# GpSimd makes the low parts of the third and fourth weight chunk in four feed-forward stages

**Trace summary.** How to read it: one execution, slowest core, us unless ns; L and a number is a source line. 1 busy time by engine, 2 the same in 40 slices (tenths; PEclk the granted TensorE clock), 3 DMA queues, 4 the chain that set the end, 5 groups by cost and what they waited for, 6 DMA issues and landing times.

```text
span 1515.1 us, 22326 instructions
## 1 busy us (share of the span) xinstructions
PE 1482.7 (98%) x9258; PEld 1317.9 (87%) x9258; DVE 1177.7 (78%) x1394; ACT 819.8 (54%) x998; POOL 49.6 (3%) x40
## 2 busy tenths in 40 slices
PE   8999999899999999999999899999999999999998
PEld 6888889898888988888888888889888889988886
DVE  6988989689889778889667798888866566786654
ACT  6645354575553575444577665455645445565442
POOL 1000015200000000000000000000000000000000
PEclk9999999999999999999999999999999999999999
DMA  8988955279889559889534398897555555465551
GB/s 286 310 290 285 340 190 167 84 253 309 297 281 324 178 192 305 291 284 310 163 112 142 131 302 291 284 327 247 189 187 181 182 166 168 141 220 179 185 183 66
DMA packets 275972, 341.69 MB, mean 226 GB/s; under 512 B 6931, under 2 KB 256939, under 8 KB 275872
## 3 DMA queue, kind: packets, MB, share of 16 engines
q1 hardware_dynamic: 273904, 334.74, 66.8%
q0 software_dynamic: 1968, 5.54, 1.1%
HBM read 339.18 MB, written 2.63 MB: 226 GB/s over the span
## 4 chain that ended last, share of the span: by engine, by line
PE 87%; DVE 7%; ACT 4%; issue 1%; DMA 1%; DVEq 0%; SPq 0%; ACTq 0%
PE banks L1688 43%; PE banks L1689 22%; PE banks L1620 5%; PE banks L1622 5%; PE banks L1621 5%; DVE w_lo L990 1%; ACT w_hi L533 1%; DVE xn L1061 1%; DVE ada_acc L1108 1%; ACT xs L563 1%; DVE x_res L1134 1%; PE banks L1760 1%; ACT xn L552 1%; DVE xs L1009 1%; DMA ada<-in_ada_w 1%
## 5 line engine op out<-in xcount | busy, mean ns | idle before, releaser
L1688 PE MATMUL banks<-xs,w_hi 128*128 128x512 f32 x1952 | 687.4, 396 | 3.6 <-DVE w_lo L990 3.6
L990 DVE TENSOR_TENSOR w_lo<-raw,w_hi 128x2048 fp32r<-128x2048 f32 (+1 forms) x241 | 538.1, 2237 | 169.3 <-ACT w_hi L533 169.0
L533 ACT ACTIVATE w_hi<-raw 128x2048 fp32r<-128x2048 f32 (+1 forms) x249 | 464.3, 1868 | 217.7 <-PE banks L1689 182.8
L1689 PE MATMUL banks<-xs,w_lo 128*128 128x256 f32 x1952 | 547.9, 281 | 0.0
L1688 PEld LDWEIGHTS banks<-xs,w_hi 128*128 128x128 f32 x1952 | 368.4, 189 | 92.1 <-DVE w_lo L990 4.8
L1688 PE MATMUL banks<-g_pair,w_hi 128*128 128x512 f32 x1056 | 370.4, 393 | 0.0
L1689 PEld LDWEIGHTS banks<-xs,w_lo 128*128 128x128 f32 x1952 | 368.8, 189 | 0.0
L1689 PE MATMUL banks<-g_pair,w_lo 128*128 128x256 f32 x1056 | 294.7, 279 | 0.0
L1688 PEld LDWEIGHTS banks<-g_pair,w_hi 128*128 128x128 f32 x1056 | 197.9, 187 | 47.1
L1689 PEld LDWEIGHTS banks<-g_pair,w_lo 128*128 128x128 f32 x1056 | 197.9, 187 | 0.0
L1108 DVE SCALAR_TENSOR_TENSOR ada_acc<-ada,c_act,ada_acc 128x1152 f32<-128x1152 f32 x124 | 175.3, 1414 | 9.3 <-DMA ada<-in_ada_w 6.5
(11 more groups left out here) (302 smaller groups left out, 1696.0 us busy)
## 6 DMA issues: line engine op xcount, KB each, us to landing
ada<-in_ada_w SPq DMA_DIRECT2D x128, 576.0 KB, 6.5
raw<-in_ffn_wg SPq DMA_DIRECT2D x44, 1024.0 KB, 5.4
raw<-in_ffn_wu SPq DMA_DIRECT2D x44, 1024.0 KB, 5.4
raw<-in_ffn_w_in SPq DMA_DIRECT2D x43, 1024.0 KB, 6.3
raw<-in_ffn_wd SPq DMA_DIRECT2D x32, 1024.0 KB, 5.2
raw<-in_ffn_w_out SPq DMA_DIRECT2D x16, 1024.0 KB, 5.2
raw<-in_ffn_wd SPq DMA_DIRECT2D x16, 768.0 KB, 4.6
raw<-in_attn_w_qkv SPq DMA_DIRECT2D x12, 1024.0 KB, 5.3
```

The source lines that it names most:

```text
L533: act.activation(w_hi[:, s, 0:width(c)], raw[:, s, 0:width(c)], ACT.Copy).then_inc(hi_ready, 1)
L990: dve.tensor_tensor(w_lo[:, s, 0:width(c)], raw[:, s, 0:width(c)], w_hi[:, s, 0:width(c)].bitcast(F32), ALU.subtract).then_inc(lo_ready, 1)
L1688: pe.matmul(o, wh[:, k, m], pair, start=first, stop=False, skip_group_check=True)
L1689: return pe.matmul(o[:, 0:T], wl[:, k, m], pair[:, 0, :], start=False, stop=last, skip_group_check=True)
```

**Old kernel.**

- time, median of 3 (lowest to highest): 1517.85 us (1516.86 to 1518.26)
- the profiled execution's own span: 1515.1 us
- PE busy (TensorE matmuls): 1482.7 us, 98%
- PEld busy (TensorE weight loads, beside PE): 1317.9 us, 87%
- DVE busy (VectorE): 1177.7 us, 78%
- ACT busy (ScalarE): 819.8 us, 54%
- POOL busy (GpSimd): 49.6 us, 3%
- HBM traffic: 226 GB/s over the span
- mean granted TensorE clock: 0.998 of full

**Task.**

```python
D_MODEL, SEQ, D_FF = 1024, 256, 2816

def _swiglu(x, w_in, w_out):                       # first block, two of them
    gate, up = jnp.split(x @ w_in, 2, axis=-1)
    return (jax.nn.silu(gate) * up) @ w_out

def swiglu(h, wg, wu, wd):                         # second block, four of them
    return (jax.nn.silu(h @ wg) * (h @ wu)) @ wd

# each one, with the norm ahead of it
h = h + 0.5 * _swiglu(_rmsnorm(h, ffn1_norm[i]), ffn1_w_in[i], ffn1_w_out[i])
...
h = modulate(rms_norm(x, ln_ffn1[i]), sh1, sc1)
x = x + 0.5 * g1[:, None, :] * swiglu(h, ffn1_wg[i], ffn1_wu[i], ffn1_wd[i])
```

**Modification.** The set of chunks whose low part GpSimd makes grows by the third and fourth chunk of each of the stages 2, 7, 9 and 11, eight chunks of 128 x 2048 in all. VectorE's `split` passes over them. GpSimd's subtractions are placed among its DMA issues in the order of the stages, and the semaphore that a chunk's readers wait for, with its count, is worked out from its place in the list. The instruction is the same subtraction with the same operands.

```diff
--- before.py
+++ after.py
@@ -111,7 +111,7 @@
 TURN_BANKS = (6, 7, 0)
 
 
-POOLED = range(BASE[1] + 4, BASE[1] + 12)
+POOLED = tuple(range(BASE[1] + 4, BASE[1] + 12)) + tuple(BASE[n] + i for n in DEFER for i in (2, 3))
 
 
 COLS = {}
@@ -312,8 +312,8 @@
         def low_part(c):
 
             if c in POOLED:
-                return pool_lo_ready, c - POOLED[0] + 1
-            return lo_ready, c - (len(POOLED) if c > POOLED[-1] else 0)
+                return pool_lo_ready, POOLED.index(c) + 1
+            return lo_ready, c - sum(p < c for p in POOLED)
 
         def deferred(n):
 
@@ -497,13 +497,19 @@
                 pool.wait_ge(ev("score_zero"), par + 1)
             pool.wait_ge(x_ready, 8)
             pool.dma_start(skew, bias_rows.unsqueeze(1).to_broadcast([HA, P, SKEW])).then_inc(ev("skew_out"), 16)
-            for c in POOLED:
-                s = c % SLOTS
-                pool.wait_ge(hi_ready, c - 1)
-                pool.tensor_tensor(w_lo[:, s, :], raw[:, s, :], w_hi[:, s, :].bitcast(F32), ALU.subtract)\
-                    .then_inc(pool_lo_ready, 1)
+
+            def lows(n):
+                for c in POOLED:
+                    if BASE[n] <= c < BASE[n + 1]:
+                        s = c % SLOTS
+                        pool.wait_ge(hi_ready, c - 1)
+                        pool.tensor_tensor(w_lo[:, s, :], raw[:, s, :], w_hi[:, s, :].bitcast(F32), ALU.subtract)\
+                            .then_inc(pool_lo_ready, 1)
+
+            lows(1)
             pool.wait_ge(x_ready, 8 * 2)
             pool.dma_start(ub[:, 0:2, :], a["p"]).then_inc(ev("p_in"), 16)
+            lows(2)
 
             pool.wait_ge(ev("skew_out"), 16)
             pool.wait_ge(x_ready, 8 * 2)
@@ -512,12 +518,15 @@
                 src = bass.AP(skewed.tensor, P - 1 + at, [[SKEW - 1, P], [P * SKEW, HA], [1, n]])
                 pool.dma_start(bias_t[:, :, (P if n == T else 0):(P if n == T else 0) + n], src)\
                     .then_inc(ev("bias_in"), 16)
+            lows(7)
+            lows(9)
             pool.wait_ge(x_ready, 8 * 8)
             pool.dma_start(ln_rows[:, 0, :], a["sgu_ln_g_2"][0:1, :].to_broadcast([P, D])).then_inc(ev("sgu_in"), 16)
             pool.dma_start(ln_rows[:, 1, :], a["sgu_ln_b_2"][0:1, :].to_broadcast([P, D])).then_inc(ev("sgu_in"), 16)
             pool.dma_start(w_mix, a["w_mix"]).then_inc(ev("sgu_in"), 16)
             pool.dma_start(b_mix, a["sgu_b_s_2"].rearrange("a g t -> a (g t)").to_broadcast([2, KT * P]))\
                 .then_inc(ev("sgu_in"), 16)
+            lows(11)
 
 
         @block.scalar
@@ -983,7 +992,7 @@
 
             def split(c):
 
-                if c >= TOTAL:
+                if c >= TOTAL or c in POOLED:
                     return
                 s = c % SLOTS
                 dve.wait_ge(hi_ready, c - 1)
```

**Outcome.** New time over old: 1.0122, so slower.

The kernel became slower: 1536.24 us (median of 4, 1535.03 to 1536.58) against 1518.05 us before (1516.86 to 1519.02), ratio 1.0122, 95% interval 1.0110 to 1.0133. That is 18.2 us more, where 4 us less had been forecast. The spans of the two profiled executions differ by 1533.2 - 1515.1 = 18.1 us.

What follows compares the result with a forecast made beforehand. TensorE, busy 98% of the span, was taken to bound the kernel. Between 3.6 and 4.8 us of its standing would go, less a little for the SiLU: about 3.9 us, giving 1514.0 us, between 1512.6 and 1516.4.

Steps and rivals of the forecast that it cites:

- VectorE's operations keep their length beside GpSimd: Norm chain on VectorE: not slowed by GpSimd's subtractions, on the evidence of 684 ns for 128x512 in stage 1.
- The gain that was forecast: TensorE's waits for low parts in the four stages: between 3.6 and 4.8 us of standing goes, about 3.9 us.
- the limit that the prediction had named as the next one: Stage 2, fourth chunk: first SiLU is done by 332.51, so only about 1.0 us of the wait can go.
- GpSimd's timing: Stage 2: GpSimd ends the third and fourth low parts at about 325.8 and 330.4, margins of 1.4 and 2.2 us.
- The rival: GpSimd late with third chunk, or later load starving fifth or sixth, 1 to 2 us a stage: about 1522 us; slower 0.06.

**Why the prediction was wrong.**

**The main cause.** GpSimd's subtractions read SBUF, and while one of them runs, a VectorE instruction with two SBUF inputs stands until it ends. The first two norm products of each of the four stages (`xn = x * scale * rstd`, both tensors in SBUF) fell under them: the two took 6.33 to 6.43 us together in place of 0.87, the longer of them up to 4.77 us in place of 0.48. These products begin the chain that makes the normed activations, and the third weight chunk is the first that is multiplied with those. So TensorE stood 15.0 us longer ahead of it, 3.1 to 4.1 us in each stage. With VectorE keeping all low parts and GpSimd doing one idle subtraction of the same size at that place, the kernel took 1532.47 us; with GpSimd writing a constant for as long at the same place it took 1517.45 us, beside 1518.14 us before. The two runs differ in whether GpSimd reads. They also differ in one instruction of 3.60 us against two of 1.81 us, but with the fill both products were through before even the first of the two had ended.

The Trainium skill, "SBUF — State Buffer", section "Who interferes with whom", has this as a rule: a VectorE instruction with two SBUF inputs contends with a GpSimd instruction that reads SBUF, not with one that only writes it, and one with at most one SBUF input, outside its two-port modes, doesn't contend. The traces agree with it in all three cases: 4.77 us for the product from two SBUF tensors, 0.69 us as ever for the one that read PSUM, 0.87 us for two products beside the fill.

**The step that failed: "VectorE's operations keep their length beside GpSimd", so that the norm's chain would not slow down.** It rested on one row, a product from SBUF of 128x512 in stage 1 that took 684 ns. The row was right and proved nothing, since it never ran beside GpSimd. The timeline of the kernel before shows it, VectorE first and GpSimd below:

```profile
260.27 2.49 DVE L1380 TENSOR_TENSOR ada<-arena 128x512 f32<-128x512 f32 x4
```

```profile
253.75 4.62 POOL L503 TENSOR_TENSOR w_lo<-raw,w_hi 128x2048 fp32r<-128x2048 f32 x1 [1.49 <-ACT w_hi L533]
267.72 9.11 POOL L503 TENSOR_TENSOR w_lo<-raw,w_hi 128x2048 fp32r<-128x2048 f32 x2 [9.35 <-ACT w_hi L533]
```

The four products lie between 260.27 and 262.76, in the hole from 258.37 to 267.72. What VectorE does under the subtractions of stage 1 is of another kind, for instance the convolution's steps, which read one tensor from SBUF and one from PSUM:

```profile
220.02 11.51 DVE L1330 SCALAR_TENSOR_TENSOR banks<-arena,cols_sb,banks 128x226 f32<-128x226 f32 x31
```

31 of them in 11.51 us, 0.37 us each, across GpSimd's subtractions at 221.09 and 226.79. So stage 1 was a place where GpSimd's subtractions cost VectorE nothing to be seen, and the start of the four stages is one where they hold up the chain that TensorE waits for.

**The gain that was forecast came, in the main.** TensorE's wait of 3.6 us for the fourth chunk's low part is gone after the change; in one stage a wait of 1.5 us for the SiLU (`silu_g`) stands in its place, the limit that the prediction had named as the next one. GpSimd's timing was forecast rightly too: the two subtractions of stage 2 end at 330.09, against the 330.4 that I gave. So the step on what comes back held; what it left out is 22 us on the other side (18.2 us lost in place of 4 us won).

**The rival was named with the wrong cause.** The way to the slower side was said to be GpSimd late with the third chunk, or the later loads starving the fifth or sixth, at 1522 us. Neither was seen: with GpSimd making the third chunk's low part alone, TensorE waited for VectorE's fourth and the kernel took only 1522.09 us, and the stretch from the fourth chunk to the fifth was 0.4 us shorter in sum after the change than before; everything outside the stretch from a stage's first chunk to its fifth makes up 0.3 us of the 18.1. The profile does put 15.1 us of the weight loads' standing down to GpSimd's `w_lo`; the matmuls behind them waited for `xs` in the same moments, and a run in which no low part of those stages was GpSimd's lost 14.3 us.

**The clock was left out.** In stages 2, 7 and 11 the stand of 3.6 to 3.9 us ahead of the third chunk is followed by 3.4 us at a granted clock of 0.51, the lower level; in stage 9, after 3.0 us, the clock stays at 1.00. TensorE's busy time grew by 6.5 us for the same matmuls. The account, over the four stages: 15.0 us of standing ahead of the third chunk; 5.1 us of slower matmuls in it in stages 2, 7 and 11; 0.8 us in stage 9 at the full clock, where the matmuls of each k tile (an eighth of the width) start 0.79 us after those of the one before, as VectorE's products do; 1.5 us of the wait for the SiLU in stage 9; less 4.2 us for the wait for the fourth low part, with its restart, and 0.4 us later: 17.8 of the 18.1 us between the spans. The first and the last are read from the starts of the matmuls. The middle ones are worked out: a chunk at full clock takes 5.63 us from its start to the next one's, so of the 26.69 us from the third's start to the fourth's before, 4.2 are waits, and of the 29.88 after, 7.4 are the rest. How much of the 5.1 us is the clock's alone is open: as stage 9 shows, the pace of the activations would have cost part of it at the full clock too.

**The two halves together cost less than the whole.** With GpSimd making only the fourth chunk's low part the kernel took 1528.41 us, with only the third's 1522.09, and with both 1536.24, beside 1518.1 before: 10.3 and 4.0 us more against 18.2. Each subtraction costs by where the norm chain meets it. In stage 2 the chain is ready at 323.9 to 324.7. The third's subtraction alone ends 1.5 us later, the fourth's alone 3.6 us later, and the two back to back 6.2 us later. TensorE has the second chunk to work on meanwhile, which hides the first 1.3 to 1.5 us, and the lower clock comes on top in six of the seven stages where TensorE stood about 2 us or more.

**What to carry to other kernels.**

Before work goes to GpSimd, list the VectorE instructions that will run at the same moments and count their SBUF tensor inputs: in this kernel those with two stood until a GpSimd instruction that reads SBUF had ended, while those that read one tensor from SBUF and one from PSUM went on. A GpSimd instruction that takes 4.6 us is then a gap of up to 4.6 us in VectorE's chain, and it matters at the head of a chain that TensorE waits for. A row quoted as evidence that two engines don't disturb each other must be shown to overlap in time, and to have the operands of the instruction in question.

**What the runs showed of the hardware.**

- Between two back-to-back GpSimd subtractions VectorE got one instruction through: the first product of stage 2 reached ScalarE at 325.73, and the next was held until the second subtraction ended at 330.09. VectorE does not wait for GpSimd's queue to be empty, only for the instruction.
- GpSimd stood behind VectorE as well. With the fourth chunk's low part alone on GpSimd, its subtraction started in each stage 0.4 to 0.6 us before VectorE's own subtraction for the third chunk had ended, and took 4.90 to 5.03 us; where no such instruction ran beside it (the third chunk alone), it took 4.59 to 4.64 us.
- The stand shows as busy time of the instruction, not as idle time: VectorE's busy time rose by 4.7 us, and the chain of waits names `xn`. The maximum beside the median of a line (4754 against 480 ns) gives it away.
- GpSimd's 128x2048 subtraction took 4.62 us with a result in fp32r from two tensors and 3.60 us with a result in fp32 from one tensor read twice and overwritten in place; the 128x2048 fill took 1.81 us. Which of these differences makes the 1.0 us wasn't tried.
- TensorE's granted clock fell to half after stands of 3.6 to 3.9 us in three stages, and after stands of 2.0 to 2.1 us in three stages of the kernel with the fourth chunk alone. But it stayed full after the stand of 3.0 us in stage 9 of the change, so the length of the stand alone did not decide it.
